# Row table fills, query copies and the first weight load of a two-layer encoder put in another place

### Which function is being tuned?

```python
for layer in range(DEPTH):                                # DEPTH = 2
    h = rms_norm(x, g_mix[layer])
    proj = h @ w_in[layer]                                # q,k,v of A and C; latents c_q, c_kv, k_rope of B
    qa, ka, va, c_q, c_kv, k_rope, qc, kc, vc = split(proj)
    out_a = dilated_attention(qa, ka, va)                 # 6 heads of 64
    q = rms_norm(c_q, g_q) @ w_uq                         # latents 384 -> 6 heads of 64 + 32 rotary
    kv = rms_norm(c_kv, g_kv) @ w_ukv                     # latents 256 -> 6 heads of 64 + 64
    out_b = softmax((q_nope k_nope^T + rope(q_rope) rope(k_rope)^T) * 96 ** -0.5) v
    out_c = neighbourhood_attention(qc, kc, vc, rpb)      # 4 heads of 64
    x = x + concat(rms_norm(out_a), rms_norm(out_b), rms_norm(out_c)) @ w_o[layer]
    h = rms_norm(x, g_ffn[layer])
    x = x + (swiglu(h) if layer == 0 else moe_swiglu(h))  # D_FF 2816; 8 experts of 3584, top 2
return rms_norm(x, g_final)
```

### Which lines change?

There are four edits. GpSimd's six fills are queued behind the second layer's gains and behind a wait for the third gate product of the dense stage. ScalarE copies the queries of the B heads out ahead of the high parts of the first pair's weights, where they came after them; VectorE copies and rotates the rotary columns ahead of the first pair's low parts, with scratch from another region. The second pair's key product is cut in half around the first two score products, and its splits, which stood between the first two exponentials and behind the first two row maxima, move into attention steps 0 and 1. The latents' weights of the first layer are loaded as two halves, the first ahead of the first gain and of the second row tile.

```diff
     j += [(("v", NT - 1, i), "AD"[i]) for i in range(2)]
     j += [(("qn", t, i), "A") for t in range(NT) for i in range(2)]
     j += [(("kvn", t, i), "D") for t in range(NT) for i in range(2)]
-    j += prep_jobs(0) + prep_at(1, 1)
-    j += [(("S", 0), "D"), (("S", 1), "D")]
+    j += prep_jobs(0)
+    j += [(("S", 0), "D"), (("S", 1), "D")] + prep_at(1, 1)
     for g in range(STEPS):
         if g + 2 < STEPS:
             j.append((("S", g + 2), "X" if PAIRS[(g + 2) // 8][0] == "B" else "D"))
...
     if PAIRS[p][0] == "B":
         return [name[2:] for name, _ in prep_at(p, k)]
+    if p == 1 and k < 3:
+        return [(1, k)] if k < 2 else []
     return table.get(k, [])
...
         x_in = [sem(f"x_loaded_{t}") for t in range(NT)]
         x_saved, x_back = ([sem(f"x_{what}_{t}") for t in range(NT)] for what in ("saved", "reloaded"))
         in_high, in_low = sem("high_parts_of_w_in_made"), sem("low_parts_of_w_in_made")
+        first_in = sem("first_half_of_latent_weights_loaded")
         ident_in, mix_in = sem("identity_loaded"), sem("first_gain_loaded")
         act_link = sem("act_order")
         rpb_in, pad_set, pad_out = sem("position_bias_loaded"), sem("pad_set"), sem("pad_stored")
...
         def _(sp):
             sp.dma_start(x3[:, 0, :], a["x"][0, 0:P, :]).then_inc(x_in[0], 16)
             sp.dma_start(tab[:, 0:T_COS], a["tables"][:, 0:T_COS]).then_inc(ident_in, 16)
+            half = ND // 2 * P
+            sp.dma_start(ring[:, 0:ND // 2 * DB].rearrange("p (k c) -> p k c", k=ND // 2),
+                         wsrc(a["w_in"][0][0:half, :], COL_B, DB)).then_inc(first_in, 16)
             sp.dma_start(g_mix, a["g_mix"][0].partition_broadcast(P)).then_inc(mix_in, 16)
             sp.dma_start(x3[:, 1, :], a["x"][0, P:2 * P, :]).then_inc(x_in[1], 16)
             for n, (key, loads, last) in enumerate(entries):
...
                         sp.wait_ge(filled, J.filled(*last_use))
                 if key[1:] == ("o", 1):
                     sp.wait_ge(pv_done, key[0] * STEPS + STEPS - 6)
+                if n == 0:
+                    loads = [(half // P * DB, ND // 2, DB, wsrc(a["w_in"][0][half:, :], COL_B, DB))]
                 for (o, k, c, src) in loads:
                     s = (n % 2) * RING + o
                     sp.dma_start(ring[:, s:s + k * c].rearrange("p (k c) -> p k c", k=k), src)\
...
                         nc.gpsimd.tensor_tensor(b3, b3, cm, ALU.add).then_inc(strip_ready, 1)
                 if l == 0:
-                    for i in range((NU + 1) * UNIT // SEQ):
-                        pool.dma_start(rows_dram[UNIT + i * SEQ:UNIT + (i + 1) * SEQ, :], a["x"][0]).then_inc(filled_before, 16)
                     pool.wait_ge(gains_free, 1)
                     for dst, src in layer_gains(1):
                         pool.dma_start(dst, src.partition_broadcast(P)).then_inc(gains_in, 16)
+                    pool.wait_ge(filled, J.filled(0, "g", 2))
+                    for i in range((NU + 1) * UNIT // SEQ):
+                        pool.dma_start(rows_dram[UNIT + i * SEQ:UNIT + (i + 1) * SEQ, :], a["x"][0]).then_inc(filled_before, 16)
             pool.wait_ge(y_ready, LAYERS * NT)
             pool.dma_start(wr, a["w_router"][0].rearrange("(k p) e -> p k e", p=P)).then_inc(router_in, 16)
...
                     nc.tensor.matmul(b[:, :], q, qkh[:, p % 2, 1, i, :], start=False, stop=True).then_inc(filled, 1)
                 for name, _ in prep_at(1, 1):
-                    prep(l, name)
+                    prep(l, name, range(0, ND // 2))
                 scores(0)
                 scores(1)
+                for name, _ in prep_at(1, 1):
+                    prep(l, name, range(ND // 2, ND))
                 def weigh(g):
                     h, t = divmod(g, NT)
...
             def prep_high(l, p, ks):
                 for k in ks:
                     for w, i in parts_at(p, k, HIGH_AT):
-                        if (p, w) != (1, 1):
-                            high_of_head(l, p, w, i)
+                        high_of_head(l, p, w, i)
             def in_high_part(l, key, j, w=0):
                 n = n_of[(l, key + (PAIRS[j][0] if key == "qk" else ""))]
-                act.wait_ge(loaded[n % 2], full_at[n])
+                if (l, key) == (0, "b") and j < ND // 2:
+                    act.wait_ge(first_in, 16)
+                else:
+                    act.wait_ge(loaded[n % 2], full_at[n])
                 nc.scalar.copy(in_high_words(key, j, w), in_words(ring, l, key, j, w)).then_inc(in_high, 1)
             def first_norm_turned(l, t):
...
                     turned_high_parts(l, "cT", t)
                 copy_out(vac3[:, NT - 1, 0:WA], (l, "v", NT - 1, 0), WA)
                 act.wait_ge(emptied["D"], J.emptied(l, "cT", 0, 0))
-                for w in (1, 0):
-                    in_high_part(l, "qk", 0, w)
                 for t in range(NT):
                     for i in range(2):
                         b = bank(l, "qn", t, i)
                         nc.scalar.mul(qn4[:, t, 3 * i:3 * i + 3, :], b[:, 0:3 * QKB], QSCALE["B"])\
                             .then_inc(emptied["A"], 1)
                 for w in (1, 0):
+                    in_high_part(l, "qk", 0, w)
+                for w in (1, 0):
                     in_high_part(l, "qk", 1, w)
                 prep_high(l, 0, range(8))
                 expo(l, 0)
-                for i in range(2):
-                    high_of_head(l, 1, 1, i)
                 expo(l, 1)
                 for g in range(STEPS):
                     if g % 2 == 0:
...
             def prep_low(l, p, ks):
                 for k in ks:
                     for w, i in parts_at(p, k, LOW_AT):
-                        if (p, w) != (1, 1):
-                            low_of_head(l, p, w, i)
+                        low_of_head(l, p, w, i)
             highs = [0]
...
                 r = rl[:, h % 2, :].unsqueeze(2).to_broadcast([P, NT, HD])
                 nc.vector.tensor_tensor(on[:, :, h * HD:(h + 1) * HD], o, r, ALU.mult).then_inc(o_out, 1)
-            def rotate(x1, x2, cos, sin, n):
-
-                w = [sc_flat[:, i * 384:i * 384 + n * 16].rearrange("p (n c) -> p n c", c=16) for i in range(2)]
-                w += [st_flat[:, i * 384:i * 384 + n * 16].rearrange("p (n c) -> p n c", c=16) for i in range(2)]
+            def rotate(x1, x2, cos, sin, n, scratch):
+
+                w = [scratch[:, i * 384:i * 384 + n * 16].rearrange("p (n c) -> p n c", c=16) for i in range(4)]
                 for dst, s, f in ((w[0], x1, cos), (w[1], x2, sin), (w[2], x1, sin), (w[3], x2, cos)):
                     last = nc.vector.tensor_tensor(dst, s, f, ALU.mult)
                 link(last)
                 nc.vector.tensor_tensor(x1, w[0], w[1], ALU.subtract)
                 return nc.vector.tensor_tensor(x2, w[2], w[3], ALU.add)
-            sc_flat = soft[:, 5 * SEQ:7 * SEQ]
-            st_flat = soft[:, 3 * SEQ:5 * SEQ]
             def add_to_x(l, job, t, i):
                 xs = x3[:, t, 512 * i:512 * i + 512]
                 nc.vector.tensor_tensor(xs, bank(l, *job), xs, ALU.add).then_inc(emptied["D"], 1)
...
                 kr = cn[:, :, RQ + RKV:DB]
                 cosk = tab[:, T_COS:T_SIN].rearrange("p (t h c) -> p t h c", t=NT, h=HB)[:, :, 0, :]
                 sink = tab[:, T_SIN:T_DIST].rearrange("p (t h c) -> p t h c", t=NT, h=HB)[:, :, 0, :]
-                link(rotate(kr[:, :, 0:16], kr[:, :, 16:32], cosk, sink, NT))
+                link(rotate(kr[:, :, 0:16], kr[:, :, 16:32], cosk, sink, NT, soft[:, 3 * SEQ:7 * SEQ]))
                 for t in range(NT):
                     turned_low_parts(l, "cT", t)
                 copy_out(vac3[:, NT - 1, WA:WA + WC], (l, "v", NT - 1, 1), WC)
...
                         nc.vector.tensor_copy(kv[:, :, QKB:160], b[:, :, 1, :]).then_inc(emptied["D"], 1)
                 for w in (1, 0):
                     in_low_part(l, "qk", 1, w)
-                prep_low(l, 0, range(8))
                 for t in range(NT):
                     nc.vector.tensor_copy(kvn4[:, t, :, HD:QKB], kr[:, t, :].unsqueeze(1).to_broadcast([P, HB, ROPE]))
                 dve.wait_ge(emptied["A"], J.emptied(l, "qn", NT - 1, 1))
                 q3 = qn.rearrange("p (n c) -> p n c", c=QKB)
                 cosq = tab[:, T_COS:T_SIN].rearrange("p (n c) -> p n c", c=16)
                 sinq = tab[:, T_SIN:T_DIST].rearrange("p (n c) -> p n c", c=16)
-                rotate(q3[:, :, HD:HD + 16], q3[:, :, HD + 16:QKB], cosq, sinq, NT * HB).then_inc(rope_ready, 1)
+                rotate(q3[:, :, HD:HD + 16], q3[:, :, HD + 16:QKB], cosq, sinq, NT * HB, soft[:, 0:3 * SEQ])\
+                    .then_inc(rope_ready, 1)
+                prep_low(l, 0, range(8))
                 dve.wait_ge(rope_ready, l + 1)
                 row_max(l, 0)
                 row_max(l, 1)
-                for i in range(2):
-                    low_of_head(l, 1, 1, i)
                 for g in range(STEPS):
```

### Where does the old version spend its time?

One profiled execution on the slowest core, in us unless ns is written; L12 is line 12 of the kernel. 1 busy time (PEld: TensorE's weight loads), 2 busy tenths in 40 slices (PEclk: granted clock), 3 DMA queues, 4 the chain that ended last, 5 costly groups with the idle time before them and its releaser, 6 DMA issues.

```text
span 2519.2 us, 40197 instructions
## 1 busy us (share of the span) xinstructions
PE 2397.2 (95%) x16824; PEld 2240.2 (89%) x16825; DVE 741.2 (29%) x1499; ACT 571.1 (23%) x1116; POOL 120.9 (5%) x108
## 2 busy tenths in 40 slices
PE   7899959999999899999989999999989999999998
PEld 7888847888889788779989999999989999999996
DVE  5466734433646366741010000010010010100104
ACT  3255512222424255511010001011010010100102
POOL 1120100000001030100000000000000000000001
PEclk9999979999999999999999999999999999999999
DMA  8210454332222210348765566688766787787883
GB/s 257 91 41 8 136 180 131 101 98 91 83 107 86 84 49 1 117 176 322 290 257 217 201 232 255 252 303 296 289 254 258 271 302 290 285 300 294 328 306 119
DMA packets 204695, 488.68 MB, mean 194 GB/s; under 512 B 5089, under 2 KB 31856, under 8 KB 204128
## 3 DMA queue, kind: packets, MB, share of 16 engines
q1 hardware_dynamic: 193392, 434.60, 47.0%
q0 software_dynamic: 8944, 42.91, 5.5%
q10 hardware_dynamic: 2176, 8.39, 0.8%
HBM read 465.17 MB, written 37.49 MB: 200 GB/s over the span
## 4 chain that ended last, share of the span: by engine, by line
PE 89%; DMA 4%; DVE 3%; issue 2%; ACT 2%; SPq 0%; DVEq 0%; ACTq 0%
PE ps L1073 34%; PE ps L1088 17%; PE ps L972 10%; PE ps L983 5%; PE ps L779 4%; PE ps L923 4%; PE ps L757 3%; DMA weight_ring<-in_w_o_dram 2%; DMA weight_ring<-in_w_in_dram 1%; PE ps L800 1%; PE ps L799 1%; PE ps L802 1%; PE ps L790 1%; PE ps L791 1%; PE ps L792 1%
## 5 line engine op out<-in xcount | busy, mean ns | idle before, releaser
L1073 PE MATMUL ps<-hT,attention_arena 128*128 128x132 f32 (+3 forms) x4096 | 529.5, 285 | 22.3 <-issue 21.3
L1073 PEld LDWEIGHTS ps<-hT,attention_arena 128*128 128x128 f32 x4096 | 510.3, 192 | 24.2 <-issue 24.2
L1888 DVE TENSOR_TENSOR attention_arena<-ps,attention_arena 128x256 f32<-128x256 f32 x224 | 95.1, 425 | 1202.4 <-ACT attention_arena L1417 1202.4
L1073 PE MATMUL ps<-hT,weight_ring 128*128 128x132 f32 (+3 forms) x3072 | 395.3, 284 | 0.0
L1073 PEld LDWEIGHTS ps<-hT,weight_ring 128*128 128x128 f32 x3072 | 380.6, 190 | 0.0
L1417 ACT ACTIVATE attention_arena<-ps 128x256 f32<-128x256 f32 x224 | 86.0, 384 | 1131.7 <-PE ps L1073 1131.6
L1088 PE MATMUL ps<-attention_arena 128*128 128x132 f32 (+3 forms) x2048 | 266.7, 283 | 0.0
L1088 PEld LDWEIGHTS ps<-attention_arena 128*128 128x128 f32 x2048 | 254.6, 190 | 0.0
L972 PE MATMUL ps<-x_high,w_parts 128*128 128x512 f32 x704 | 223.4, 398 | 1.6 <-DVE x_low L1646 1.6
L1088 PE MATMUL ps<-attention_arena,weight_ring 128*128 128x132 f32 (+3 forms) x1536 | 200.0, 283 | 0.0
L1088 PEld LDWEIGHTS ps<-attention_arena,weight_ring 128*128 128x128 f32 x1536 | 190.9, 190 | 0.0
(11 more groups left out here) (268 smaller groups left out, 2628.8 us busy)
## 6 DMA issues: line engine op xcount, KB each, us to landing
attention_arena<-in_e_w_dram SPq DMA_DIRECT2D x96, 2048.0 KB, 12.2
weight_ring<-in_e_w_dram SPq DMA_DIRECT2D x72, 2048.0 KB, 12.2
weight_ring<-in_w_dram SPq DMA_DIRECT2D x22, 1024.0 KB, 6.9
weight_ring<-in_w_dram SPq DMA_DIRECT2D x4, 2816.0 KB, 10.8
weight_ring<-in_w_o_dram SPq DMA_DIRECT2D x4, 2048.0 KB, 8.1
attention_arena<-rows_by_slot POOLq DMA_DIRECT2D x8, 1024.0 KB, 11.3
results_by_slot<-attention_arena ACTq DMA_DIRECT2D x8, 1024.0 KB, 10.2
weight_ring<-in_w_in_dram SPq DMA_DIRECT2D x2, 3072.0 KB, 11.1
```

Source lines behind the costliest of these rows:

```text
L1073: last = nc.tensor.matmul(ps[:, f % 2, m * UNIT:m * UNIT + n], w[:, k, i * P:(i + 1) * P], XT[:, k, 0:n], start=(k == 0), stop=(k == ND - 1))
L1888: tt(eh[:, f % EHS, :], ps[:, f % 2, UNIT:2 * UNIT], esil[:, f % 2, :], ALU.mult).then_inc(gu_free, 1)
```

### How long did it take before?

| | before |
|---|---|
| median of 3 runs | 2518.91 us (2517.82 to 2520.44) |
| profiled execution | 2520.9 us, its span 2519.2 us |
| mean granted TensorE clock | 0.979 |
| PE busy | 2397.2 us, 95% |
| DVE, ACT, POOL busy | 741.2, 571.1, 120.9 us |
| DMA | 488.68 MB, mean 194 GB/s |

### What was expected?

TensorE, busy for 95% of the span, sets the time, so only its idle stretches and the half-speed work behind them can be won: 2518.9 - 27 - 16 - 8 + 12 = 2480 us, range 2467 to 2493.

### Did it help?

Faster: a run takes 1.3% less time than it did.

| | before | after |
|---|---|---|
| median | 2519.68 us (4 runs) | 2486.85 us (4 runs, 2485.23 to 2487.44) |
| ratio | | 0.9869, 95% interval 0.9852 to 0.9886 |
| span of the profiled execution | 2519.2 us | 2485.4 us |
| PE busy | 2397.2 us | 2393.0 us |

The account below looks back on a forecast made before the run.

Parts of the forecast that it names:

- the opening of attention: At the start of attention in both layers: moving the second pair's key splits into the steps wins 4 us a layer, 8 us.
- The fills and w_o: At the first layer's output projection: without the row table fills, TensorE's 25.3 us wait for w_o ends, winning 27 us.
- The fills in the dense stage: In the dense products: a weight load behind the moved fills lands 45 us later, costing a stall of about 12 us.
- The query copies: At the query products of both layers: copying queries first removes 13.0 us of waits, 16 us with the slow clock.
- Loading half of the latents' weights first: At the first layer's start: delays first gain and second row tile by as much as it brings weights forward, winning nothing.

### Why was the prediction right in direction and size?

The kernel went from 2519.68 to 2486.85 us; forecast were 2480, with 2467 to 2493. Four of the five terms were met to within 1.5 us and one, the opening of attention, was not.

**The fills and w_o: right.** The step was that the six fills of the row table starve the load of w_o's second half, and that this costs 27 us. Measured: when the fifth attention step's probabilities were transposed the changed kernel was 10.22 us ahead, at the start of the dense products 37.94 us, so 27.7 us were won between. The load takes 8.1 us where it took 45.2, and the wait of 25.3 us is gone. With the fills alone put back it is 25.3 us again, and the kernel takes 2501.5 us.

**The fills in the dense stage: right.** The step was that a weight load issued just behind the fills lands some 45 us later, that three products split ahead cover most of it, and that 12 us are left. Measured: the load 45.2 us, a wait of 10.0 us, and 260.55 - 247.32 = 13.2 us in all. Of the 3.2 us beyond the wait some 2.1 are the clock behind it: from 434 to 440 us the granted clock is 0.50, which is 1.2 of 2.4 GHz, where it was 1.00 until 424 us, and three matmuls take 1.28 us in place of 0.70 until 441. With the fills in the second layer's attention the products take 248.2 us and the kernel 2474.2 us, so 12.3 us are the fills' and 0.9 are not: those stand at the start of the products, where the half clock lasts 2 us longer than before.

**The query copies: right.** The step was that copying the queries ahead of a weight copy removes 13.0 us of waits and 3 us of slow matmuls over both layers. Measured: 8.8 and 8.7 us, 17.5 in all; from 84 to 102 us the granted clock rose from 0.81 to 1.00. With this order alone put back the kernel takes 2502.1 us, some 15 us more, and the waits are 12.8 us. By the traces this is more than the fills' net 27.7 - 13.2 = 14.5 us; put back one at a time the two cost 15.3 and 14.7 us by the medians, too near to be ranked. The rotation on VectorE, moved in the same edit, was not put back alone.

**The opening of attention: wrong.** The step was that moving the second pair's key splits out of the opening, with half a product in the gap, is worth 4 us a layer. Measured, from the end of the key and value products to the fifth attention step, the opening won 0.6 us in the first layer and 0.8 in the second. In four variants that also had the new opening it won 1.7 to 3.3 and 0.8 to 2.3 us, 2.6 to 4.2 us over both layers, so even the best of them has about half of the 8 us. With the opening alone put back the kernel took 2489.1 us, a ratio of 0.9870 against 0.9869: by the medians nothing that can be told. Two things failed. The matmuls at 134.10 us are a turn, the four transposes of one step's probabilities; they were read as the first turn and are the second; the first stood at 129.99 us, behind 1.00 us of waiting. So the gap that could be closed was smaller than the row seemed to say. And the wait of 3.0 us for the low parts of the second pair's keys was expected to go with the splits' old place in VectorE's list, but it goes with the PSUM bank that these splits give back. Each job takes the bank of the job six places earlier. Before, six places behind the second pair's product came the second turn; now the product is two places later in the list and the third turn comes there. Its first low parts are made from 122.29 us on, between row maxima, and its second from 126.65 to 128.05; the third turn starts at 128.20, after a wait of 3.25 us, and runs at half speed as the second did. The wait of 1.00 us a layer is gone in all five traces; what the opening was worth in all, 1.4 to 4.2 us, changed with the clock granted behind the wait that stayed (0.61 to 1.00 in the first layer). Whether splits made earlier would end the wait was not tried.

**Loading half of the latents' weights first: right as far as is shown.** It was forecast to bring nothing. In the trace of the changed kernel the query products start at 75.99 us, 0.8 us earlier than before (76.79). But in the five variants, all with the same first load, they start between 76.16 and 77.04 us, so the 0.8 us may be chance. It was not put back alone.

The sum by measured terms is 27.7 + 17.5 + 0.8 + 1.8 - 13.2 - 0.8 = 33.8 us, the difference of the spans. The forecast was a gain of 38.9 us. The opening is short of it by 6.2 us and the dense stage cost 1.2 more, while w_o and the query copies gave 0.7 and 1.5 us more than forecast. The range of 2467 to 2493 us was wide enough for one term missed by 6 us.

**Why 45 us.** The 2 MB load of w_o alone takes 8 us, a dense load of 1 MB alone 7. Beside the fills the engines alternate between the two queues packet by packet: from 395 to 410 us the fills moved 123 packets and the weights 122, and from 388 to 420 us 224 and 192. The fills' packets carry 47 KB and the weights' 1 KB, so the load hardly moves until the fills are done: from 388 to 420 us the weights got 0.20 MB, and once the fills' bytes were through, at 426 us, the weights came at some 340 GB/s until 434. With the same fills cut into column halves, in packets of 3.9 KB, the counts were 2366 and 2051 (1157 and 1156 from 405 to 420 us), the load took 37.5 us, the wait fell from 10.0 to 2.4 us, and the kernel took 2476.2 us. The Trainium skill, "DMA: Bandwidth & Descriptors", section "Queues, rings and completion order", says that each engine goes round the queues that have work and changes at packet boundaries; by that rule the counts of packets should be alike and the bytes not, and the traces agree.

The main cause of the outcome: TensorE no longer waits for the query copies of either layer (17.5 us with the slow clock behind the waits) nor for w_o in the first layer (27.7 us), while the fills' collision came back in the dense stage at about half its price (13.2 us, 12.3 of them the fills').

### What carries over to other kernels?

A bulk copy that no one needs soon should not only leave the critical load alone, it should lie where every load beside it is asked for more than its own length ahead: here a load that landed 45 us after its issue cost 25.3 us of waiting at w_o and 10.0 us in the dense stage, and one that landed after 38.5 us cost nothing in attention. Where it can't be moved, cut it so that its packets come nearer in size to those of the loads beside it; here that took a wait of 10.0 us to 2.4. And before pricing a reordered wait, follow the buffer as well as the list: ask which later job takes the bank that the slow step gives back.

### What did the runs show of the hardware?

- Here two queues shared the DMA engines by packets, not by bytes: 123 packets of some 42 KB beside 122 of 1 KB in 15 us, and 1157 of 3.9 KB beside 1156 of 1 KB.
- Cutting the fills into twelve copies with rows of 2 KB gave packets of 3.9 KB (9.15 MB in 2366), not of 2 KB. Why was not tried.
- The smaller packets cost nothing in total rate: from 386 to 420 us they moved 9.15 MB, with 2.08 MB of weights beside them, where the large ones moved 10.49 and 0.20 MB from 388 to 420 us; in sum 11.2 MB in 34 us and 10.7 MB in 32 us. The fills themselves ended later, as the weights had more of the rate: the last one landed at 437 us in place of 429.
